# Attention of a transformer block: positional logits of two heads side by side, and diff logits as products of high and low parts

### Which function is being tuned?

```python
logit_d = jnp.einsum('bqhcd,bkhcd->bchqk', dq_b, dk) * diff_scale      # h = 4, c = 2, d = 64
logit_d = jnp.where(allowed[:, None, None], logit_d + bias[:, None], NEG_INF)
p_d = jax.nn.softmax(logit_d, axis=-1)
attn_d = p_d[:, 0] - lam * p_d[:, 1]
o_d = jnp.einsum('bhqk,bkhd->bqhd', attn_d, dv)
o_d = _rms_norm(o_d, diff_sub_norm) * (1.0 - lam_init)
logit_m = jnp.einsum('bqhd,bkhd->bhqk', q_b, k_m) * mla_scale          # h = 4, d = 128 + 64
logit_m = jnp.where(allowed[:, None], logit_m, NEG_INF)
o_m = jnp.einsum('bhqk,bkhd->bqhd', jax.nn.softmax(logit_m, axis=-1), v_m)
...
out = (mixed * jax.nn.silu(g)) @ w_out
```

### What does the change do?

Latent items run in the order of `latent_item`: two heads in turn on one tile of queries. The product without position is made as before, at its item; the positional products of both heads are made together at the second one, on rows 0 to 63 and 64 to 127 of the array. The latent logits have two banks, the transposes and outputs one bank for each kind, and four buffers hold the latent weights. The diff queries and keys are split into fp32r high and low parts as they are evacuated (ScalarE writes the high part, VectorE the low), and a diff map is the sum of three products. VectorE's and ScalarE's work on latent maps comes one item later. The split of the output projection's first weights, and GpSimd's part of it, stand behind the attention.

```diff
+    qTl, kTl = (at(n, [P, 4, SEQ], F32R, w_hi_at + 8192 * i) for i, n in enumerate(("qT_lo", "kT_lo")))
...
+        return bank[6 if kind == "d" else 7]
+
+    def latent_item(j):
+
+        return 2 * (j // 8) + j % 2, j % 8 // 2
...
-    DVE_TRD = (0, 1, 2, 4, 6, 8, 10, 12, 16, 18)
+    N_SPLIT_TRD, DVE_TRD = 8, (8, 10, 12, 16, 18)
...
-        lo_upto(B[-1]["end"] + 2)
         for h in range(4):
             rsqrt(4, 4 * h)
+        lo_upto(B[-1]["end"] + 2)
...
-            for c in range(2):
-                pe.matmul(bank[2 * (i % 2) + c][:, :], qT[64 * c:64 * c + 64, h, t * P:(t + 1) * P],
-                          kT[64 * c:64 * c + 64, h, :], start=True, stop=True).then_inc(s("d_qk"), 1)
+            for a, (qq, kk) in enumerate(((qT, kT), (qT, kTl), (qTl, kT))):
+                for c in range(2):
+                    last = pe.matmul(bank[2 * (i % 2) + c][:, :], qq[64 * c:64 * c + 64, h, t * P:(t + 1) * P],
+                                     kk[64 * c:64 * c + 64, h, :], start=(a == 0), stop=(a == 2))
+                    if a == 2:
+                        last.then_inc(s("d_qk"), 1)
 
         def latent_logits(i):
-            h, t = divmod(i, 4)
-            tk, r0 = slice(t * P, (t + 1) * P), 64 * (h % 2)
-            if i >= 1:
-                pe.wait_ge(s("m_max"), i)
-            pe.matmul(bank[4][:, :], qnT[:, h, tk], knT[:, h, :], start=True, stop=False)
-            pe.matmul(bank[4][:, :], qpT[r0:r0 + 64, h // 2, tk], kpT[r0:r0 + 64, h // 2, :], start=False, stop=True
-                      ).then_inc(s("m_qk"), 1)
+
+            h, t = latent_item(i)
+            if i >= 2:
+                pe.wait_ge(s("m_max"), i - 1)
+            pe.matmul(bank[4 + i % 2][:, :], qnT[:, h, t * P:(t + 1) * P], knT[:, h, :], start=True, stop=False)
+            if i % 2:
+                for j in (i - 1, i):
+                    h, t = latent_item(j)
+                    r0 = 64 * (h % 2)
+                    pe.matmul(bank[4 + j % 2][:, :], qpT[r0:r0 + 64, h // 2, t * P:(t + 1) * P], kpT[r0:r0 + 64, h // 2, :],
+                              start=False, stop=True).then_inc(s("m_qk"), 1)
...
             if 2 <= i < 18:
                 weights_transposed("d", i - 2)
+            if i < 16:
+                latent_logits(i)
             if i >= 3:
                 values_product("m", i - 3)
-            if i < 16:
-                latent_logits(i)
             if 2 <= i < 18:
+                values_product("d", i - 2)
                 weights_transposed("m", i - 2)
-                values_product("d", i - 2)
...
             for n in range(a, b):
-                if n in DVE_TRD:
+                if n < N_SPLIT_TRD:
+                    dve.wait_ge(s("trd_by_act"), n + 1)
+                    dve.scalar_tensor_tensor(transposed_lo[n], bank[TRD_BANK[n]][:, :], transposed_gain[n],
+                                             transposed_to[n].bitcast(F32), ALU.mult, ALU.subtract).then_inc(s("trd_by_dve"), 1)
+                elif n in DVE_TRD:
...
-            if i in (9, 10):
-                hi_upto(B[-1]["end"] + i - 8)
+        latent_sum(15)
+        dve.wait_ge(s("m_o"), 16)
+        for h in (2, 3):
+            latent_part(h).then_inc(s("mixed_ready"), 1)
         head_gated(3)
+        hi_upto(B[-1]["end"] + SPLIT)
         mixed_lo(KT - 1, KT)
```

More of the change, by code:

```diff
@@ L254, in build @@
     q_gain = at("q_gain", [P, 3])
-    gate_b = at("gate_b", [1, D], F32, w_hi_at)
+    gate_b = at("gate_b", [1, D], F32, w_hi_at + 8192 * (2 * SPLIT - 1))
     pe_at = top[0]
@@ L266, in build @@
     r = Region(S1)
-    cosb, sinb, keys, lim_c = r("cos", [P, TT, 32]), r("sin", [P, TT, 32]), r("keys", [P, SEQ]), r("lim_c", [P, TT])
+    cosb, sinb = r("cos", [P, TT, 32]), r("sin", [P, TT, 32])
+    keys_at = r.o
+    keys, lim_c = r("keys", [P, SEQ]), r("lim_c", [P, TT])
     pro = r.o
@@ L307, in build @@
     r = Region(h1_at)
-    qT, kT = r("qT", [P, 4, SEQ]), r("kT", [P, 4, SEQ])
+    qT, kT = r("qT", [P, 4, SEQ], F32R), r("kT", [P, 4, SEQ], F32R)
+    qTl, kTl = (at(n, [P, 4, SEQ], F32R, w_hi_at + 8192 * i) for i, n in enumerate(("qT_lo", "kT_lo")))
     qnT, knT = r("qnT", [P, 4, SEQ]), r("knT", [P, 4, SEQ])
@@ L312, in build @@
     nmax, sums, rsum = r("nmax", [P, 4]), r("sums", [P, 4]), r("rsum", [P, 4])
-    nmax2, sums2, rsum2 = r("nmax2", [P, 2]), r("sums2", [P, 2]), r("rsum2", [P, 2])
-    mask, LM, ATM = r("mask", [P, TT, SEQ]), r("LM", [P, 2, SEQ]), r("ATM", [P, 2, 4, P])
-    gate_sum = r("gate_sum", [P, D])
+    nmax2, sums2, rsum2 = r("nmax2", [P, 4]), r("sums2", [P, 4]), r("rsum2", [P, 4])
+    mask, ATM, gate_sum = r("mask", [P, TT, SEQ]), r("ATM", [P, 2, 4, P]), r("gate_sum", [P, D])
+    LM = [r(f"LM{i}", [P, SEQ]) for i in range(3)] + [at("LM3", [P, SEQ], F32, keys_at)]
     r = Region(qm_at)
@@ L492, in build, with item_bank @@
     GATE_BANK = (4, 6)
-    def item_bank(kind, j):
-        return bank[5 + (2 * j + (kind == "m")) % 3]
+    def item_bank(kind):
+        return bank[6 if kind == "d" else 7]
+    def latent_item(j):
+        return 2 * (j // 8) + j % 2, j % 8 // 2
     slot_loaded = [sem(f"slot_loaded{i}") for i in range(len(slot_buf))]
@@ L548, in build @@
                      + [knT[:, f, :] for f in range(4)] + [kpT[:, f, :] for f in range(2)])
+    transposed_lo = [qTl[:, f, :] for f in range(4)] + [kTl[:, f, :] for f in range(4)]
     transposed_gain = ([q_gain[:, 0:1]] * 4 + [col("dk")] * 4 + [q_gain[:, 1:2]] * 4 + [q_gain[:, 2:3]] * 2 + [col("mkn")] * 4
@@ L552, in build @@
     TRD_BANK = (*range(8), *range(2, 8), *range(2, 8))
-    DVE_TRD = (0, 1, 2, 4, 6, 8, 10, 12, 16, 18)
+    N_SPLIT_TRD, DVE_TRD = 8, (8, 10, 12, 16, 18)
     def evacuated(n):
-        mine = n in DVE_TRD
-        return "trd_by_dve" if mine else "trd_by_act", sum((m in DVE_TRD) == mine for m in range(n + 1))
+        mine = n < N_SPLIT_TRD or n in DVE_TRD
+        return "trd_by_dve" if mine else "trd_by_act", sum(m < N_SPLIT_TRD or (m in DVE_TRD) == mine for m in range(n + 1))
     S = {}
@@ L985, in weights_transposed @@
-        def weights_transposed(kind, j):
[L987 to L996, removed]
+            for a, (qq, kk) in enumerate(((qT, kT), (qT, kTl), (qTl, kT))):
[4 more added lines that the diff above has]
+                        last.then_inc(s("d_qk"), 1)
@@ L997, in weights_transposed @@
+        def weights_transposed(kind, j):
+            out = item_bank(kind)
+            pe.wait_ge(s("d_w" if kind == "d" else "m_exp"), j + 1)
+            if j >= 1:
+                pe.wait_ge(s(kind + "_o"), j)
+            src = AM[:, j % 2, :] if kind == "d" else LM[j % 4][:, :]
             for kt in range(4):
-                last = pe.transpose(out[:, kt * P:(kt + 1) * P], src[:, j % 2, kt * P:(kt + 1) * P], ident[:, :])
+                last = pe.transpose(out[:, kt * P:(kt + 1) * P], src[:, kt * P:(kt + 1) * P], ident[:, :])
@@ L1002, in values_product @@
             pe.wait_ge(s(kind + "_at"), j + 1)
-            h = j // 4
+            h = j // 4 if kind == "d" else latent_item(j)[0]
             for kt in range(4):
                 at_, v = ((AT, dv) if kind == "d" else (ATM, vm))
-                last = pe.matmul(item_bank(kind, j)[:, 0:P], at_[:, j % 2, kt, :], v[:, kt, h * P:(h + 1) * P],
+                last = pe.matmul(item_bank(kind)[:, 0:P], at_[:, j % 2, kt, :], v[:, kt, h * P:(h + 1) * P],
                                  start=(kt == 0), stop=(kt == 3))
@@ L1035, in _ @@
         for f in MIXED_ORDER[:-1]:
[L1036 to L1039, removed]
+            if f >= 6:
+                pe.wait_ge(s("d_o" if f == 6 else "m_o"), 16)
+                pe.wait_ge(s("mixed_ready"), f - 2)
             transposed(mixed, f, bank[f]).then_inc(s("tr2_low" if f < 4 else "tr2_high"), 1)
@@ L1059, in _ @@
                 last.then_inc(s("gate_mm"), 1)
-                pe.wait_ge(s("mixed_ready"), 5)
+                pe.wait_ge(s("mixed_ready"), 6)
                 f = MIXED_ORDER[-1]
@@ L1643, in _ @@
                 act.wait_ge(lo_ready, c["end"])
-                act.dma_start(gate_b[:, :], A["gate_b"]).then_inc(s("gate_b_loaded"), 16)
                 for i in range(4):
@@ L1647, in _ @@
             wait_chunk(c)
+            if c is B[-1]:
+                act.dma_start(gate_b[:, :], A["gate_b"]).then_inc(s("gate_b_loaded"), 16)
             for t in range(4):
@@ L1670, in exps @@
             for c in range(n_maps):
-                n = n_maps * (i % 2) + c
-                P_, m_, s_ = ((LP[:, i % 2, c, :], nmax, sums) if kind == "d" else (LM[:, i % 2, :], nmax2, sums2))
+                n = 2 * (i % 2) + c if kind == "d" else i % 4
+                P_, m_, s_ = ((LP[:, i % 2, c, :], nmax, sums) if kind == "d" else (LM[i % 4][:, :], nmax2, sums2))
                 act.wait_ge(s(kind + "_max"), n_maps * i + c + 1)
@@ L1680, in weights_out @@
             dst = (AT if kind == "d" else ATM)[:, j % 2, :, :].rearrange("p a b -> p (a b)")
```

(47 more changed lines are left out.)

### What does the profiler show before the change?

One profiled execution on the slowest core, in us unless ns is written; L12 is line 12 of the kernel. 1 busy time (PEld: TensorE's weight loads), 2 busy tenths in 40 slices (PEclk: granted clock), 3 DMA queues, 4 the chain that ended last, 5 costly groups with the idle time before them and its releaser, 6 DMA issues.

```text
span 750.8 us, 9440 instructions; the slowest of 8 cores (746.5 to 750.8 us)
## 1 busy us (share of the span) xinstructions
PE 699.7 (93%) x3852; PEld 428.0 (57%) x3852; DVE 339.5 (45%) x652; ACT 226.2 (30%) x405; POOL 175.4 (23%) x87
## 2 busy tenths in 40 slices
PE   0889999999999999999997999999999999899975
PEld 0456677767885655576655564555576666543321
DVE  5777995354786579763325123111402028710000
ACT  3534324323227666661113132110110136601010
POOL 2504612020149975010313222121220000000000
PEclk9999999999999999999999999999999999999998
DMA  8998342131231331039544658668794799999994
GB/s 260 316 302 296 113 133 78 57 109 59 69 101 60 133 103 37 7 112 304 201 163 126 236 167 287 232 224 280 238 338 153 262 311 325 337 332 316 337 331 164
DMA packets 52764, 150.36 MB, mean 200 GB/s; under 512 B 3945, under 2 KB 5481, under 8 KB 52722
## 3 DMA queue, kind: packets, MB, share of 16 engines
q1 hardware_dynamic: 44480, 134.63, 54.4%
q10 hardware_dynamic: 8242, 15.15, 6.3%
HBM read 145.03 MB, written 4.46 MB: 199 GB/s over the span
## 4 chain that ended last, share of the span: by engine, by line
PE 75%; issue 11%; DVE 6%; DMA 5%; ACT 2%; ACTq 1%; SPq 0%; POOLq 0%; POOL 0%; DVEq 0%
PE psum L767 34%; PE psum L1107 10%; DMA raw<-in_ada_w 5%; PE psum L1006 3%; PE psum L835 2%; PE psum L1310 2%; PE psum L1050 2%; PE psum L998 2%; PE psum L982 2%; PE psum L973 2%; PE psum L1290 2%; PE psum L981 1%; DVE AM L2205 1%; PE psum L1337 1%; PE psum L1119 1%
## 5 line engine op out<-in xcount | busy, mean ns | idle before, releaser
L673 POOL TENSOR_TENSOR rstd<-stat,neg_half 128x1 f32<-128x1 f32 (+5 forms) x17 | 29.7, 1744 | 366.9 <-DVE stat L2053 211.6
L767 PE MATMUL psum<-w_hi,h_hi 128*128 128x512 f32 (+1 forms) x256 | 104.6, 409 | 1.8 <-DVE h_lo L2027 1.8
L767 PE MATMUL psum<-w_hi,h_lo 128*128 128x512 f32 (+1 forms) x256 | 100.0, 391 | 0.0
L767 PE MATMUL psum<-w_lo,h_hi 128*128 128x512 f32 (+1 forms) x256 | 99.9, 390 | 0.0
L662 POOL TENSOR_TENSOR w_lo<-raw,w_hi 128x2048 fp32r<-128x2048 f32 x11 | 50.2, 4562 | 129.5 <-DVE w_hi L1927 129.5
L767 PEld LDWEIGHTS psum<-w_hi,h_hi 128*128 128x128 f32 x256 | 48.1, 188 | 23.7 <-issue 10.9
L767 PEld LDWEIGHTS psum<-w_lo,h_hi 128*128 128x128 f32 x256 | 48.1, 188 | 10.5
L767 PEld LDWEIGHTS psum<-w_hi,h_lo 128*128 128x128 f32 x256 | 48.1, 188 | 10.2 <-issue 1.0
L1998 DVE TENSOR_SCALAR steps<-keys,thr 128x512 bf16<-128x512 f32 x112 | 52.6, 546 | 2.4 <-PE psum L835 2.4
L1107 PE MATMUL psum<-raw,h_own 128*64 128x512 f32 x208 | 49.2, 602 | 0.0
L688 POOL TENSOR_SCALAR steps<-keys,thr 128x512 bf16<-128x512 f32 x16 | 35.3, 2217 | 50.9 <-PE psum L835 42.0
(11 more groups left out here) (465 smaller groups left out, 1252.2 us busy)
## 6 DMA issues: line engine op xcount, KB each, us to landing
raw<-in_w_in SPq DMA_DIRECT2D x43, 1024.0 KB, 8.7
raw<-in_ada_w SPq DMA_DIRECT2D x12, 1024.0 KB, 16.0
raw<-in_w_out SPq DMA_DIRECT2D x7, 1024.0 KB, 7.2
slot_pe<-in_w_in SPq DMA_DIRECT2D x7, 1024.0 KB, 9.6
bias_scratch<-bias_out ACTq DMA_DIRECT2D x16, 256.0 KB, 4.2
raw<-in_w_sc_proj SPq DMA_DIRECT2D x4, 1024.0 KB, 9.8
bias<-bias_scratch ACTq DMA_DIRECT2D x12, 256.0 KB, 3.1
slot_h_end<-in_w_in SPq DMA_DIRECT2D x3, 1024.0 KB, 10.8
```

What stands on the lines that cost most here:

```text
L673: pool.tensor_tensor(rstd[:, a:a + n], stat[:, a:a + n], neg_half[:, 0:n], ALU.pow).then_inc(s("rstd_ready"), 1)
L767: last = pe.matmul(out, lhs, rhs, start=(i == 0 and k == 0 and a == 0), stop=(i == c["halves"] - 1 and k == HK - 1 and a == 2))
```

### How long did it take before?

| | |
|---|---|
| time, median of 3 (lowest, highest) | 757.43 us (756.45, 757.85) |
| the profiled execution | 752.81 us, span 750.8 us on the slowest core |
| TensorE busy | 699.7 us, 93% of the span |
| VectorE, ScalarE, GpSimd busy | 339.5, 226.2, 175.4 us |
| granted TensorE clock, mean of a core | 0.993 to 0.998 |
| chain that ended last | TensorE 75%, VectorE 6%, DMA 5%, ScalarE 2% |

### Faster or slower?

Faster: a run takes 1.2% less time than it did.

The changed kernel takes 748.67 us (median of 4, 747.07 to 749.76) where the kernel before takes 757.22 us (median of 4): a ratio of 0.9884, 95% interval 0.9871 to 0.9897, so 8.8 us less. The forecast was 749.7 us.

What follows compares the result with a forecast made beforehand. TensorE was taken to set the pace where the change acts. Terms: 8.4 + 3.4 - 2 - 2 = 7.8 us less, giving 749.7 us, between 744.5 and 755.5.

Steps and rivals of the forecast that it cites:

- the pairing of the positional products: Latent items: two heads side by side take one TensorE slot, 1.05 us less per pair, 8 pairs, 8.4 us less.
- Two microseconds charged for bursts of VectorE and ScalarE: Attention loop: shorter items and an order tighter for ScalarE let bursts show, 2 us more.
- the removal of that split: Output projection's weight split leaves the loop; expected to hide under the own rows' product behind the attention, no gain counted.
- The split diff products: Diff logits: three split passes replace fp32 products, 0.2 us less per item, 3.4 us less over 16.
- 2 us at the start for the low parts: Start of attention: ScalarE evacuates all eight diff transposes and VectorE subtracts behind it, 2 us more.
- The bounds given for this term: Diff logits: the 3.4 us gain could be 6 us less time or 1 us more.
- Nothing later has a fixed time of its own: Behind the attention: loads follow the freed slots, so all of the 7.8 us should reach the end.
- The case in which the change would have been slower: Full load and gap per split pass (5 us), 8.4 us taken back, output product 2 us late: about 761 us.

Runs made afterwards that it cites:

- the old order: Kernel before with the weight split moved behind the attention and the split diff products with their evacuation added, positional products each alone; ratio 0.9979.

### Why was the prediction right, and which of its steps were not?

The forecast was 749.7 us; 748.67 us were measured. The likeliest case had a gain of 7.8 us, and it was 8.8. The sizes below are those of the attention stretch, from GpSimd's first mask operation at the end of the projections to the last product of the own rows: 126.8 us before and 118.1 after. Its parts are the start (up to the first transpose of diff weights), the items (up to the last latent value product) and the own rows. That the sum came within 1.0 us is in part luck, as the last paragraph of this section shows.

**The main cause is the pairing of the positional products.** With those products made one by one again, and all else of the change kept, the kernel took 1.0011 times the time of before instead of 0.9884 times, and the attention stretch 127.7 us instead of 118.1. TensorE is the limit of that stretch: a positional product on 64 of its rows takes 1.05 us alone, and two on different halves 1.06 us side by side. The argument was that one slot, the time of such a product, goes away for each of 8 pairs, 8.4 us. Undoing the pairs cost 9.6 us: a pair of items took 11.62 us instead of 10.37, 1.25 us more and not 1.05, because one change from a 64-row to a 128-row product goes with the slot (0.20 us).
**The order that the pairs need costs something, and the forecast had no term for it there.** Without the pairs the new order took 2.0 us more than the old one. Of this 1.5 us are the end of the loop: from the start of the last diff products to the end of the last value product it took 15.15 us, and 13.66 in the old order. TensorE's own waits are only 0.3 us of that difference (1.58 us against 1.28); what makes the rest is not shown. The net worth of order and pairs is therefore 7.6 us with split products (125.7 to 118.1 us) and 6.6 us with fp32 ones (125.5 to 118.9 us).

**Two microseconds charged for bursts of VectorE and ScalarE that would show in the loop: this step failed.** In the changed kernel TensorE was busy for 10.00 of 10 us from 250 to 310 us; its only waits are at the ends of the loop. The reason given for a charge was half of an argument for a gain. In the kernel before, VectorE was busy 9.79 of 10 us (290 to 300 us) where the split of the output projection's weights fell among the items, and TensorE only 9.45. I gave the removal of that split no term, as if it had hidden before. Moving it behind the attention, alone, took the kernel before to 0.9984 times its time (0.9974 to 0.9994) and the items from 90.4 to 89.1 us. It does hide at its new place: the own rows took 18.6 to 18.7 us in every kernel. That the new order cost 2.0 us, as much as was charged, is a coincidence: most of it lies at the end of the loop, and not in bursts within.

**The split diff products: the right direction, mis-sized.** I took 0.85 us for the group of products and 3.4 us for 16 items; it measured 0.89 us against 1.06, 0.17 us an item, and 2.1 us over the 13 groups that lie in the items. I charged 2 us at the start for the low parts; it was 1.4 us in the changed kernel and 2.3 us in the old order, with the first three groups' gain already in these numbers. The net is 0.8 us in the changed kernel and -0.2 us in the old order, where the forecast had 1.4. With fp32 diff products the kernel took 0.9891 times the time of before, so as a time this part can't be told from nothing. It is the larger part of the code and the smallest of the gain. The bounds given for this term, 6 us less to 1 us more, did not follow from its own figures: passes that take about 1.0 us instead of 1.06 still give 1 us over 16 items and do not cost 1.

**Nothing later has a fixed time of its own: right.** What the attention stretch saved, 8.7 us, is what the kernel saved, 8.8 us. The rest behind the own rows took 400.9 to 404.0 us before and 402.5 to 405.4 after, by core, and 399.9 to 405.8 in two variants.

**The errors partly cancel, and that is luck.** Step by step from the kernel before, the moved weight split gave 1.3 us, the split products then cost 0.2, the new order cost 2.0, and the pairs gave 9.6: 8.7 us. The forecast had 0, a gain of 1.4, a cost of 2 and a gain of 8.4 in their place: 7.8 us. So 1.3 us and 1.2 us too little were set against 1.6 us too much, and the 2 us charged for bursts that were not there stood in for the order's 2.0 us. The case in which the change would have been slower was added up wrongly as well: its three terms (5, 8.4 and 2 us) on top of the forecast make 765 us and not 761. None of the three came.

### What carries over to other kernels?

Where TensorE is the limit, count its slots: here a product that used half of the rows cost a whole slot and a change between 64 and 128 rows, and a partner for the other half gave it back, once two banks and an order were found for it. Count what that order costs at the ends of the loop too. An engine with 9.8 of 10 us busy is a warning even when TensorE looks 95% busy beside it: the missing 5% was the jam's cost, and moving foreign work out of the loop is worth trying by itself. A split that saves passes has to pay for the making of its low parts, and if that stands on the path between two stages it can cost what the passes save.

### What did the runs show of the hardware?

A VectorE operation with two inputs in SBUF that begins while GpSimd sums or subtracts two tiles of SBUF stands still until GpSimd has ended. The weighted sum of 128x512 takes 0.75 us by itself. In the kernel before one began at 286.96 us beside a GpSimd subtraction of 285.29 to 289.82 us and ended at 290.37; in the changed kernel one began at 241.13 beside GpSimd sums that ended at 241.74 and ended at 242.29. Both end 0.55 us behind GpSimd. Even a subtraction of one column took 0.66 us instead of 0.16. Operations with one input, or with one of two in PSUM, were not held: the maxima kept their 0.69 us in the same stretches, and a reciprocal during the same GpSimd sum took 0.17 us, as without the sums. Nor does every GpSimd operation hold the weighted sum for its whole time. In the kernel before one ran in 0.75 us beside GpSimd's multiplications by a column (timeline):

```profile
239.28 3.39 POOL L712 TENSOR_SCALAR raw<-raw,c_act 128x512 f32<-128x512 f32 x2
240.49 0.75 DVE L2205 SCALAR_TENSOR_TENSOR AM<-LP,rsum 128x512 f32<-128x512 f32 x1
```

Only those that began within 0.4 us of such a multiplication's start were longer, and they ended 1.22 to 1.23 us behind that start, where the multiplication itself takes 1.56: in the run with fp32 diff products one that began 0.09 us behind took 1.14 us (at 246.16 us). The Trainium skill, "SBUF — State Buffer", section "SBUF: two separate sides", calls the port pair that VectorE and GpSimd share an exclusive lock held for the whole instruction. The rows beside sums and subtractions agree with it: the loser waits for the end and is not merely slowed. The rows beside multiplications do not: there the wait ended before GpSimd's operation did.

This makes a start of uneven steps. GpSimd's work begins with the end of the projections whatever the other engines do, so 0.5 us saved on ScalarE ahead of it was lost at the next GpSimd operation (start 19.2 us with and without), while the changed kernel without GpSimd's gate products and sums had a start of 18.8 us.

A product on 64 rows alone, between products on 128, takes more than one on 128: 1.05 us against 0.86 us for the same 512 columns in fp32. What follows on 128 rows takes longer too: 0.20 us more for the value products (1.98 instead of 1.78), and 0.59 us instead of 0.44 for four transposes behind diff products on 64 rows. The split group of six products, 0.89 us, is 0.19 us above three times the 0.23 us at which the projections' products follow each other.
